# Triangular inverse by doubling: X from transposes of the updated transpose and a ScalarE copy

**Trace summary.** The page is one execution under the profiler, slowest core; times in us unless marked ns, Lnnn a source line. Parts: engine busy times, 40 slices in busy tenths (PEclk is TensorE's granted clock), DMA queues, the critical chain, the costliest instruction groups (busy, mean ns, idle before and its releaser), DMA issues.

```text
span 1478.4 us, 18311 instructions
## 1 busy us (share of the span) xinstructions
PE 1406.2 (95%) x7495; PEld 1146.6 (78%) x7495; DVE 742.9 (50%) x1368; ACT 571.8 (39%) x866; POOL 74.3 (5%) x93
## 2 busy tenths in 40 slices
PE   5999998998999999999998989889899999999998
PEld 3678886887878888888886878778787777777787
DVE  3467544734543333333437674765554555555553
ACT  4452124122333222223334636355323555557331
POOL 3003101310000000000000000000000000000000
PEclk9999998999999999999999999999999999999999
DMA  9243234221613333333332423333234332332221
GB/s 357 75 129 100 86 100 128 83 63 56 227 59 100 100 99 89 98 93 102 94 92 77 123 72 112 99 89 100 57 100 129 86 94 78 86 86 76 85 82 57
DMA packets 222413, 148.49 MB, mean 100 GB/s; under 512 B 8029, under 2 KB 211026, under 8 KB 221818
## 3 DMA queue, kind: packets, MB, share of 16 engines
q1 hardware_dynamic: 217136, 133.48, 31.0%
q10 hardware_dynamic: 5194, 13.84, 2.6%
HBM read 143.55 MB, written 3.75 MB: 100 GB/s over the span
## 4 chain that ended last, share of the span: by engine, by line
PE 78%; DVE 10%; ACT 5%; DMA 3%; issue 2%; SPq 2%; POOL 0%; ACTq 0%; DVEq 0%
PE bank L811 21%; PE bank L813 21%; PE bank L812 21%; DVE w_lo L1613 2%; DMA s_csB<-row_scratch 2%; PE bank L1092 2%; PE bank L1112 1%; ACT w_hi L1187 1%; PE bank L972 1%; PE bank L958 1%; PE bank L1101 1%; PE bank L969 1%; SPq L750 1%; PE bank L849 1%; PE bank L1065 1%
## 5 line engine op out<-in xcount | busy, mean ns | idle before, releaser
L1613 DVE TENSOR_TENSOR w_lo<-raw,w_hi 128x1024 fp32r<-128x1024 f32 (+2 forms) x202 | 246.2, 1223 | 374.0 <-ACT w_hi L1187 372.8
L811 PE MATMUL bank<-a_hi,w_hi 128*128 128x512 f32 (+2 forms) x744 | 300.1, 403 | 6.0 <-DVE a_lo L1603 3.1
L812 PE MATMUL bank<-a_lo,w_hi 128*128 128x512 f32 (+2 forms) x744 | 293.1, 394 | 0.0
L813 PE MATMUL bank<-a_hi,w_lo 128*128 128x512 f32 (+2 forms) x744 | 292.8, 394 | 0.0
L811 PE MATMUL bank<-b_hi,w_hi 128*128 128x512 f32 x616 | 247.7, 402 | 8.9 <-DVE b_lo L1599 4.4
L1187 ACT ACTIVATE w_hi<-raw 128x1024 fp32r<-128x1024 f32 (+2 forms) x202 | 208.5, 1036 | 87.7 <-PE bank L813 73.3
L813 PE MATMUL bank<-b_hi,w_lo 128*128 128x512 f32 x616 | 240.9, 391 | 0.0
L812 PE MATMUL bank<-b_lo,w_hi 128*128 128x512 f32 x616 | 240.7, 391 | 0.0
L811 PEld LDWEIGHTS bank<-a_hi,w_hi 128*128 128x128 f32 (+2 forms) x744 | 140.4, 189 | 41.4 <-issue 11.1
L813 PEld LDWEIGHTS bank<-a_hi,w_lo 128*128 128x128 f32 (+2 forms) x744 | 140.3, 189 | 31.9 <-issue 0.3
L812 PEld LDWEIGHTS bank<-a_lo,w_hi 128*128 128x128 f32 (+2 forms) x744 | 140.7, 189 | 28.4
(11 more groups left out here) (356 smaller groups left out, 1731.1 us busy)
## 6 DMA issues: line engine op xcount, KB each, us to landing
raw<-in_w_in SPq DMA_DIRECT2D x100, 512.0 KB, 3.8
raw<-in_w_ada SPq DMA_DIRECT2D x24, 512.0 KB, 4.2
raw<-in_w_gate SPq DMA_DIRECT2D x22, 512.0 KB, 3.7
raw<-in_w_up SPq DMA_DIRECT2D x22, 512.0 KB, 3.7
early<-in_w_ada SPq DMA_DIRECT2D x16, 512.0 KB, 10.4
raw<-in_w_out SPq DMA_DIRECT2D x16, 512.0 KB, 4.0
raw<-in_w_down SPq DMA_DIRECT2D x16, 448.0 KB, 3.7
late<-in_w_ada SPq DMA_DIRECT2D x8, 512.0 KB, 8.5
```

The costliest lines, as they stand in the source:

```text
L811: mm(o, hi_k, x_hi, start=t.start and first_k, stop=False)
L812: mm(o, hi_k, x_lo, start=False, stop=False)
L813: last = mm(o, lo_k, x_hi, start=False, stop=t.stop and last_k)
L1613: tt(w_lo[s][:, 0:size], raw[s][:, 0:size], w_hi[q][:, 0:size].bitcast(F32), ALU.subtract).then_inc(ev("w_split"), 1)
```

**Timings so far.**

| | before |
|---|---|
| time, median of 3 runs | 1483.27 us (1482.21 to 1485.12) |
| profiled execution, its own time | 1479.62 us |
| profiled execution, span | 1478.4 us |
| TensorE (PE) busy | 1406.2 us, 95% |
| VectorE (DVE) busy | 742.9 us, 50% |
| ScalarE (ACT) busy | 571.8 us, 39% |
| GpSimd (POOL) busy | 74.3 us, 5% |
| granted TensorE clock, mean | 0.98 |

**Task.**

```python
GDN_HEADS = 4
GDN_HEAD_DIM = 128
CHUNK = 64
...
def gated_delta_rule_chunked(q, k, v, g, beta):
    ...
    lmat = jnp.where(strict, jnp.einsum('bhncd,bhnmd->bhncm', k_beta, k) * decay, 0.0)
    eye = jnp.broadcast_to(jnp.eye(CHUNK, dtype=f32), lmat.shape)
    tmat = lax.linalg.triangular_solve(lmat, eye, left_side=True, lower=True, unit_diagonal=True)

    u = jnp.einsum('bhncm,bhnme->bhnce', tmat, v_beta)
    w = jnp.einsum('bhncm,bhnmd->bhncd', tmat, k_beta * jnp.exp(g)[..., None])
    ...
```

**Patch.** In the rounds 1 to 5 the product that gave Z is left out, and so is VectorE's subtraction of it from X. In its place a new step, `g_x`, transposes the updated XT on TensorE into the same bank, and ScalarE copies the bank to X. The next round's Y waits for that copy. In the list of steps the filler of a round, 3 and 4 before, is 3, 2 and 3, and 3 and 3 in the last round.

```diff
     for s in range(1, LEVELS):
-        out += both("g_y", s) + [3] + (both("g_mask", s + 1) if s + 1 < LEVELS else []) + both("g_z", s) + [4]
+        out += both("g_y", s) + [3] + (both("g_mask", s + 1) if s + 1 < LEVELS else []) + both("g_z", s) + ([2] + both("g_x", s) if s + 1 < LEVELS else []) + [3]
...
         def step_g_y(h, s):
             sl, A, B = slot_of(h)
-            pe.wait_ge("x_inv", round_no(h, s - 1, LEVELS - 1))
+            if s > 1:
+                pe.wait_ge("x_kept", nth["g_x", h, s - 1])
+            else:
+                pe.wait_ge("x_inv", h + 1)
...
             if s == 1:
                 pe.wait_ge("vb", h + 1)
-            if s < LEVELS - 1:
-                for t in range(NT):
-                    ins = mm(A[:, cc(t)], XT[sl][:, cc(t)], Yc[sl][:, cc(t)], start=True, stop=True)
-                ins.then_inc(ev("z"), 1)
             for t in range(NT):
                 ins = mm(B[:, cc(t)], Yc[sl][:, cc(t)], XT[sl][:, cc(t)], start=True, stop=True)
             ins.then_inc(ev("z_turned"), 1)
+
+        def step_g_x(h, s):
+            sl, A, B = slot_of(h)
+            pe.wait_ge("xT_inv", round_no(h, s, LEVELS))
+            for t in range(NT):
+                ins = turn(A[:, cc(t)], XT[sl][:, cc(t)], ident[:])
+            ins.then_inc(ev("z"), 1)
...
+        def step_g_x(h, s):
+            act.wait_ge("z", nth["g_x", h, s])
+            do(Xf[h % 2][:], bank[2 + 2 * (h % 2)][:], ACT.Identity).then_inc(ev("x_kept"), 1)
+
...
         def step_g_z(h, s):
             sl, A, B = h % 2, bank[2 + 2 * (h % 2)], bank[3 + 2 * (h % 2)]
-            if s < LEVELS - 1:
-                dve.wait_ge("z", round_no(h, s - 1, LEVELS - 2))
-                tt(Xf[sl][:], Xf[sl][:], A[:], ALU.subtract).then_inc(ev("x_inv"), 1)
             dve.wait_ge("z_turned", nth["g_z", h, s])
             tt(XT[sl][:], XT[sl][:], B[:], ALU.subtract).then_inc(ev("xT_inv"), 1)
```

More of the change, by code:

```diff
@@ L61 @@
            "s_kept": ("qd", HG), "s_skip": ("gl_diff", HG), "s_gated": ("kdec", HG),
-           "s_scaled": ("x_inv", HG * (LEVELS - 1)), "prob_one": ("vn", HG * (NT - 1)), "t_mask": ("state", HG * (NT - 1)),
+           "s_scaled": ("x_inv", HG), "prob_one": ("vn", HG * (NT - 1)), "t_mask": ("state", HG * (NT - 1)),
            "score_read": ("o_scaled", HG)}
@@ L1140, in tensor_engine @@
                 "nf_spread": step_nf_spread, "ab_turn": step_ab_turn, "g_sum": step_g_sum, "g_spread": step_g_spread,
-                "g_kk": step_g_kk, "g_turn": step_g_turn, "g_start": step_g_start, "g_y": step_g_y,
+                "g_kk": step_g_kk, "g_turn": step_g_turn, "g_start": step_g_start, "g_y": step_g_y, "g_x": step_g_x,
                 "g_z": step_g_z, "g_uw": step_g_uw, "g_ws": step_g_ws, "g_state": step_g_state, "g_osum": step_g_osum,
@@ L1485, in scalar_engine @@
                 "dt_sp3": step_dt_sp3, "dt_scan": step_dt_scan, "evac": step_evac, "g_rows": step_g_rows, "gates_back": step_gates_back, "g_silu": step_g_silu,
-                "g_decay": step_g_decay, "g_y": step_g_y, "g_uw": step_g_uw,
+                "g_decay": step_g_decay, "g_y": step_g_y, "g_x": step_g_x, "g_uw": step_g_uw,
                 "g_osq": step_g_osq, "g_ospread": step_g_ospread, "s_rows": step_s_rows, "s_silu": step_s_silu, "s_turn": step_s_turn,
```

**Outcome.** The edit saved 0.56% of the run time.

| | before | after |
|---|---|---|
| time, median of 5 runs each | 1483.38 us (1482.21 to 1485.27) | 1475.69 us (1472.09 to 1477.88) |
| ratio after to before, 95% interval | | 0.9944 [0.9927, 0.9961] |
| profiled execution, span | 1478.4 us | 1476.6 us |

The kernel became 7.7 us faster. So the traces serve for durations, counts and waits, and the sums are held against the medians.

A forecast was written before the change was run, and what follows sets the result against it. The prediction took TensorE as the bound, busy 195.98 of 204 us between 126 and 330 us. From 1483.3 us it took 9.5 us of TensorE work and added 3 us of waiting: about 1476.5 us, range 1472 to 1482.

The forecast's parts named there:

- The gain: In five of six rounds of each head, 20 groups of transposes replace products for X: some 9.5 us less of TensorE.
- The waiting of some 3 us: TensorE waits 0.5 to 1 us on the longer chain in about five of the 20 rounds, some 3 us given back.
- The row on which the prediction leaned: On VectorE before the change, a subtraction started at 158.24 us only after a 1.23 us split and 2.45 us of taps.
- The fear of the prediction: In a round, transposes wait for VectorE's subtraction and next Y for ScalarE's copy, each with two or three filler units.
- left out of the sum: VectorE loses 20 subtractions of 0.69 us and ScalarE gains 20 copies of about 0.60 us; neither is the bound.
- The way to the slower side: Nearly every round waits for VectorE, 0.7 us or more, and again at the copy: about 1488 us; slower 0.06.

**Why the prediction was right in its result, and where a term of it missed.**

The prediction was 1476.5 us; the kernel took 1475.69 us, 7.7 us less than before (ratio 0.9944 [0.9927, 0.9961]).

**The main cause is that a transpose holds TensorE for about half the time of an f32 product, on an engine that bounds this stretch.** In the trace an f32 product of 128x128 stands as two matmuls and a transpose as one, at 274 or 275 ns each: 160 instructions and 21.1 us before, 80 and 10.6 us after. With the transposes replaced by an ordinary product with the identity, and every other part of the change kept, the kernel took 1484.31 us, ratio to before 1.0001 [0.9988, 1.0014]: all of the gain went with the transposes. In the stretch of the rounds TensorE was busy for 195.98 of 204 us before, so freed time shortens the kernel.

**The gain was put at 9.5 us, and that size holds as far as the runs can tell.** The 9.5 came from the busy time of groups (1.05 us less 0.57 us, 20 times). Busy time counts the tail of a group's last matmul, which the next work overlaps, but the tail stands in both groups and goes out in the difference. Read from where one group starts to where the next work starts, both heads' four products took 3.49 us in a round before, and the two products and the transposes take 2.49 us after: 1.00 us in each of ten pairs of rounds, 10 us. Against the identity product, both heads' transposes take 0.79 us and its products 1.70 us, 9.0 us over the ten pairs, and the kernels are 1484.31 - 1475.69 = 8.6 us apart. The five runs of the changed kernel spread over 5.8 us, so the times do not tell these sizes apart.

**The waiting of some 3 us was mostly put in the wrong place: this term missed.** The prediction had TensorE wait 0.5 to 1 us in about five of the 20 rounds for VectorE's subtraction behind a split or taps. In the trace after, that happened in one of ten pairs of rounds, at 283.67 us, and cost about 0.4 us. In the other nine the transposes did not wait; in the one looked at closely, the second head's subtraction ended at 140.53 us and the transposes began at 141.02 us. Y did not wait for ScalarE's copy. The row on which the prediction leaned, a subtraction of before that starts at 158.24 us, does not show a delay by taps: they ended at 155.46 + 2.45 = 157.91 us, and VectorE then idled 0.33 us for TensorE's product. TensorE's listed waits did grow by 3 us, but at other steps, and the kernel before with only the new list of filler has the same waits: they came from the thinner filler, for which the prediction had no term, not from the chain. In time they show little: that kernel took 1484.9 us, ratio 0.9995 [0.9979, 1.0010], at most 1.5 us longer by the interval. So the sum (1483.3 - 9.5 + 3 is 1476.8, put down as about 1476.5) came this near to the measured time partly by luck: most of the new waiting came from another place than the one forecast.

**The filler does guard the longer chain.** With the two units of filler between the product and the transposes moved behind the transposes, TensorE waited ten times for the subtraction, 3.6 us in all and 0.9 us at the longest, and in eight of ten pairs of rounds the transposes held it for 1.30 us in place of 0.79 us. The kernel took 1481.85 us, 6.2 us over the changed kernel. The fear of the prediction was real; the filler covers it in nearly all rounds.

**VectorE and ScalarE were rightly left out of the sum.** With the 20 copies on VectorE in place of ScalarE, 12.9 us of work, the kernel took 1474.99 us, ratio 0.9931 [0.9906, 0.9956], no slower than with ScalarE.

**The way to the slower side** (a wait in nearly every round, about 1488 us) did not come: one of the ten pairs of rounds waited on the new chain, about 0.4 us.

On the cost of the two operations the Trainium skill bears twice. "FP8 and Floating Point Precision", in the section "TensorE Precision Notes", has true FP32 take four passes through the array; the trace agrees, since four passes of 128 columns at 2.4 GHz (granted clock 1.00 from 138 to 142 us) would be 0.213 us, an estimate from that page, and eight products took 1.70 us, 0.2125 us each. "TensorE: Matmul & The Clock Gate", in the section "Terms", calls the transpose mode four times faster for FP32; here it is 1.70 against 0.79 us, 2.2 times, and the measurement decides.

**What to carry to other kernels.**

Where TensorE is the bound and both a matrix and its transpose are kept up to date in f32, compute one and transpose it: the trace's count of instructions shows that the transpose needs half the matmuls of a product. The price is a longer chain through two other engines, so put filler between its links; here about 1.5 us of it (the two dense slices from 139.55 to 141.02 us) was enough in nine of ten pairs of rounds, and none cost 6.2 us. Take the price of a short group from its start to the start of the next work: eight transposes are 1.03 us by busy time and 0.79 us so, and a wait that the list of waits puts at 0.23 us cost 0.51 us.

**What the runs showed of the hardware that was not expected.**

Eight transposes of 128x128 f32 hold TensorE for 0.79 us, eight f32 products of the same size for 1.70 us, so the ratio is a little over the two that the count of instructions gives. The weight loads differ as well: 140 ns at the median for a transpose, 192 ns for a product of the same tile.
